# Differential attention's row factor moved into a diagonal matmul, with a reordered first stage and a first output tile by K-steps

## The edit

In attention the second map is scaled by lam and the ratio of the two row sums and added to the unscaled first map in one pass; the remaining row factor goes into a 128x128 diagonal matrix, and the transposes become ordinary matmuls with that matrix as the moving operand. In the first stage the windowed block 1 moves behind one add, the first turn of p moves ahead of the last product of pair 3 with its copy on ScalarE moved too, and two adds of the pair `PAIR_HY` move ahead of the last sums of the second transform round. The first output tile gets other PSUM banks and waits for the merged tiles one by one.

```diff
@@ buffers and banks
+        root_diag = [sB(128) for _ in range(2)]
...
+        def out_bank(j):
+            return wide(4 + 2 * (j % 2) if j else 2)
@@ TensorE, first stage
                 first_four(3)
                 filters(4)
-                last_three(3)
+                product7(3)
+                product3(3)
                 turn_p(0)
+                product4(3)
                 turn_p(1)
                 turn_p(2)
@@ TensorE, turn_pd
                     for t in range(5 if q < 4 else 1):
-                        i = nc.tensor.transpose(wide(6)[:, t * 128:(t + 1) * 128], pd[u % 2][:, t * 128:(t + 1) * 128], ident)
+                        i = mm(wide(6)[:, t * 128:(t + 1) * 128], pd[u % 2][:, t * 128:(t + 1) * 128], root_diag[u % 2], True, True)
@@ TensorE, output projection
-                pe.wait_ge(merged_ready, KD)
                 pairs_evicted(len(PAIRS))
                 for j in range(KD):
                     w = weights("out", j)
                     if j >= 2:
                         pe.wait_ge(out_read, j - 1)
                     for k in range(KD):
-                        i = wide_mm(4 + 2 * (j % 2), w[:, k * 128:(k + 1) * 128], tile(mg, k), k == 0, k == KD - 1)
+                        if j == 0:
+                            pe.wait_ge(merged_ready, k + 1)
+                        for cols in (slice(0, S), slice(S, T)):
+                            i = mm(out_bank(j)[:, cols], w[:, k * 128:(k + 1) * 128], tile(mg, k)[:, cols], k == 0, k == KD - 1)
                     i.then_inc(w_used, 1)
@@ ScalarE, first stage
                         copied(j, 5)
                         copied(j, 6)
+                    if j == 3:
+                        turned_p(0)
...
-                for j in range(3):
+                for j in range(1, JT):
                     turned_p(j)
-                turned_p(3)
@@ VectorE, first stage
                         windowed(0)
-                        windowed(1)
                     if j == 3:
                         windowed(4)
                     if j:
                         added(j, 7)
+                    if j == 2:
+                        windowed(1)
+                    if j:
                         added(j, 3)
@@ VectorE, spectra (loop over f)
                     dve.sem_inc(U_read, 1)
+                    if f == 1:
+                        added(PAIR_HY, 2)
+                        added(PAIR_HY, 7)
...
-                added(PAIR_HY, 2)
-                added(PAIR_HY, 7)
@@ VectorE, combine
                     link(V.reciprocal(st[:, 4:6], st[:, 2:4]))
-                    link(TTn(st[:, 6:7], st[:, 5:6], dcol("neglam"), MUL))
+                    do(STT(st[:, 6:7], st[:, 5:6], dcol("neglam"), st[:, 2:3], MUL, MUL))
                     if u >= 2:
                         dve.wait_ge(pT2_full, u - 1)
-                    link(TS(pd[u % 2][:, 0:w], eb[u % 2][:, T:T + w], st[:, 6:7], None, MUL))
-                    STT(pd[u % 2][:, 0:w], eb[u % 2][:, 0:w], st[:, 4:5], pd[u % 2][:, 0:w], MUL, ADD).then_inc(pd_ready, 1)
+                    link(TS(root_diag[u % 2], ident, st[:, 4:5], None, MUL))
+                    STT(pd[u % 2][:, 0:w], eb[u % 2][:, T:T + w], st[:, 6:7], eb[u % 2][:, 0:w], MUL, ADD).then_inc(pd_ready, 1)
```

More of the change, by code:

```diff
@@ L2711, in _ @@
                     dve.wait_ge(w_used, used(l, ("out", j)))
-                    z = wide(4 + 2 * (j % 2))
+                    z = out_bank(j)
                     for s, (lo_, hi_) in enumerate(((0, S), (S, T))):
```

## The program it belongs to

```python
# long convolution: filters from a small network, times a window
h = hid @ f3
h_f, h_b = h[:, :HY_W] * window, h[:, HY_W:] * window
y = x1 * long_conv_bidir(x2 * v, h_f, h_b, bias)     # u = x2 * v is "p" below
# differential attention, per head, two softmax maps
s = einsum('bqhmd,bkhmd->bhmqk', q, k) * scale
pr = softmax(s, axis=-1)
pd = pr[:, :, 0] - lam * pr[:, :, 1]
o = einsum('bhqk,bkhe->bqhe', pd, v)
# the end of a layer
merged = g_a * (y_a @ w_br[0]) + g_b * (y_b @ w_br[1]) + g_c * (y_c @ w_br[2])
x_new = x + gate * (merged @ w_out)
```

## Where the time went without the edit

| what | value |
|---|---|
| time, median of 3 runs | 2689.14 us (2686.93 to 2691.93) |
| profiled execution | 2685.29 us, span 2683.4 us |
| TensorE busy | 2482.6 us (93%) |
| VectorE busy | 1282.2 us (48%) |
| ScalarE busy | 846.4 us (32%) |
| granted clock, attention of layer 0 (408 to 484 us) | 0.88 |
| eight passes of 128x320, in most places of the first stage | 2.32 us |
| TensorE waits for VectorE line L2197 (`added`), whole span | 17.0 us in 11 waits |
| TensorE waits for VectorE line L2421 (`combine`), whole span | 24.8 us in 18 waits |

### One profiled run, no edit

One profiled execution on the slowest core, in us unless ns is written; L12 is line 12 of the kernel. 1 busy time (PEld: TensorE's weight loads), 2 busy tenths in 40 slices (PEclk: granted clock), 3 DMA queues, 4 the chain that ended last, 5 costly groups with the idle time before them and its releaser, 6 DMA issues. The chain is left out here.

```text
span 2683.4 us, 58871 instructions
## 1 busy us (share of the span) xinstructions
PE 2482.6 (93%) x25008; PEld 1702.4 (63%) x25008; DVE 1282.2 (48%) x2290; ACT 846.4 (32%) x1628; POOL 630.6 (23%) x594
## 2 busy tenths in 40 slices
PE   6999997899899999999999999979999999999999
PEld 3557664566666767677555576646666667667765
DVE  5763427463737364432157624275545464644321
ACT  3221425542434242222032224165343333322220
POOL 1232210212222222333011332202121313133320
PEclk8999998999999999999989999999999999999999
DMA  7112130101001010322541111301010101013132
GB/s 266 63 36 71 48 102 32 40 19 35 28 28 36 28 36 29 110 68 67 195 148 48 44 63 55 126 0 41 27 36 28 36 20 43 20 44 110 63 110 71
DMA packets 41994, 165.65 MB, mean 62 GB/s; under 512 B 5200, under 2 KB 5200, under 8 KB 40208
## 3 DMA queue, kind: packets, MB, share of 16 engines
q1 hardware_dynamic: 35856, 131.09, 14.3%
q0 software_dynamic: 5888, 30.87, 3.1%
HBM read 149.88 MB, written 12.06 MB: 60 GB/s over the span
## 5 line engine op out<-in xcount | busy, mean ns | idle before, releaser
L776 PE MATMUL ps<-scr 32*32 32x32 f32 (+8 forms) x17800 | 700.3, 229 | 73.6 <-issue 24.2
L776 PEld LDWEIGHTS ps<-scr 32*32 32x32 f32 (+5 forms) x17800 | 539.4, 124 | 270.2 <-issue 224.0
L776 PE MATMUL ps<-h,ring 128*128 128x320 f32 x1280 | 391.0, 451 | 9.5 <-ACT h L1715 4.7
L828 PE MATMUL ps<-x,ring 128*128 128x320 f32 x1152 | 354.4, 449 | 21.0 <-DVE scr L2197 17.0
L776 PEld LDWEIGHTS ps<-h,ring 128*128 128x128 f32 x1280 | 246.9, 197 | 117.6 <-issue 26.7
L828 PEld LDWEIGHTS ps<-x,ring 128*128 128x128 f32 x1152 | 218.9, 195 | 119.1 <-issue 42.1
L2197 DVE TENSOR_TENSOR scr<-ps,scr 128x320 f32<-128x320 f32 x168 | 81.7, 490 | 425.5 <-PE ps L776 270.6
L607 POOL TENSOR_TENSOR ring<-ring,sums 128x512 f32<-128x512 f32 x64 | 90.5, 1414 | 701.8 <-PE ps L776 612.8
L1666 ACT ACTIVATE scr<-ps 128x320 f32<-128x320 f32 x168 | 72.8, 435 | 319.7 <-PE ps L776 225.8
L828 PE MATMUL ps<-h,ring 128*128 128x320 f32 x576 | 171.4, 438 | 0.8 <-issue 0.8
L776 PE MATMUL ps<-h,sums 128*128 128x320 f32 x576 | 170.6, 436 | 0.9 <-issue 0.6
(11 more groups left out here) (317 smaller groups left out, 3115.4 us busy)
## 6 DMA issues: line engine op xcount, KB each, us to landing
ring<-in_w SPq DMA_DIRECT2D x240, 512.0 KB, 3.5
spill<-x POOLq DMA_DIRECT2D x8, 640.0 KB, 3.6
scr<-spill POOLq DMA_DIRECT2D x2, 2560.0 KB, 10.8
x<-in_x SPq DMA_DIRECT2D x1, 2560.0 KB, 16.7
yc<-in_win POOLq DMA_DIRECT2D x2, 1280.0 KB, 7.6
x<-in_x POOLq DMA_DIRECT2D x2, 1280.0 KB, 9.6
out_y<-x POOLq DMA_DIRECT2D x8, 320.0 KB, 6.6
x<-out_y POOLq DMA_DIRECT2D x2, 1280.0 KB, 10.2
```

Of the source, the lines that this page charges most:

```text
L776: return nc.tensor.matmul(out, lhsT, rhs, start=start, stop=stop)
L828: return nc.tensor.matmul(out, lhsT, rhs, start=False, stop=stop, skip_group_check=True)
```

## A guess before measuring

TensorE, busy 93% of the span, sets the end; -8.7 (pair 2), -0.6 (turn), +2.8 (stage end), -10.2 (output) and +3 (attention) sum to -13.7 us: 2675 us, range 2665 to 2685.

## Measured

New time over old: 0.9897, so faster.

The changed kernel took 2660.27 us (median of 4 runs, 2655.38 to 2671.01) beside 2690.03 us for the kernel before: a ratio of 0.9897, 95% interval 0.9873 to 0.9921, or about -27.7 us (-34 to -21). The two intervals overlap between -29 and -21 us. The prediction, -13.7 us and 2675 us with a range of 2665 to 2685, had the direction and too small a size.

What follows compares the result with a forecast made beforehand.

Steps and rivals of the forecast that it cites:

- The output wait: Output projection: the 3.39 us wait for the last merged tile and some 1.7 us of slow passes go, -10.2 us in all.
- The wait in pair 2 and the moved turn: First stage: pair 2's wait and slow product go, -8.7 us; the earlier turn of the first p tile gives -0.6.
- paid twice: TensorE: each idle gap costs its wait and then slow work, since TensorE comes back slow; no single size given.
- The moved adds at the stage's end: First-stage end: the 2.46 us wait goes, but the gap moves behind the product: +1.4 us per layer, +2.8 in all.
- Attention: Attention, eight heads: VectorE's smaller scaling saves 0.5 us a head, doubled TensorE passes cost 0.9; about +3 us in all.
- its two terms: Attention, per head: -0.5 us from VectorE's smaller scaling, +0.9 us from doubled passes ahead of scores that VectorE awaits.
- The rival explanation tested: Attention: added passes fill TensorE's idle gaps and hold the clock up; attention part about 5 us faster; no chance given.
- The other rival: Attention: doubled passes delay scores in all 32 full units by 0.65 us, some +24 us, 2696 us; no separate chance given.

## Looking back

### Why the prediction had the direction right and the size wrong

The main cause of the measured gain, 21 to 28 us by the two measurements, is that TensorE, which sets the end at 93% busy, lost idle gaps and the slow work behind them. Two are shown by runs of one part alone. Starting the first output tile by K-steps while the last merged tiles are made took the kernel from 2688.9 to 2678.7 us (-8.6 by the ratio), and cut the stretch ahead of the first output tile from 12.4 to 7.3 us in each layer. Moving one windowed block behind an add, with one turn of p moved ahead of a product, took it to 2683.5 us (-7.0). The attention part alone, where the lower clock behind such gaps went, took it to 2680.3 us (-6.2). With some 2 us back for the moved adds, as the traces have them, these sum to about -20 us. The second measurement of the whole, -21 (-29 to -13), agrees with that. The first, -28 (-34 to -21), lies 8 us beyond it; the parts' own intervals, of 4 us to either side each, allow some of that, and the rest is open (below).

**The output wait: right.** The prediction took 3.39 us of wait and 1.7 us of slow passes behind it per layer, 10.2 us in all; the traces show 5.1 and 5.0. Behind the last gating passes the first tile now starts without idle time.

**The wait in pair 2 and the moved turn: right.** Forecast -9.3 us together; the run with these two moves alone gave -7.0 (-11 to -3), and its stretch was 4.2 us shorter in layer 1. The wait of 2.68 us is gone, and the product behind it takes 2.3 us in place of 3.96, which it took at a granted clock of 0.59: the gap was indeed paid twice. The Trainium skill, "TensorE: Matmul & The Clock Gate", section "HAM oscillation — how this bites in real kernels", describes waits for transfers after which TensorE goes on at a reduced clock. The trace agrees, with its 2.68 us of wait and 3.96 for 2.32, though this wait is for VectorE and shorter than those of that section.

**The moved adds at the stage's end: right in place, not shown in the time.** Two adds were moved ahead of VectorE's last sums so that the product that waits for them can start at once. The prediction held that removing that wait wins nothing, because the inverse transform behind it waits for VectorE's last product anyway. So it is: the wait of 2.46 us became one of 3.92 us one step later, and the transform took 5.73 us, where it took 4.06 in the kernel before. Four stretches of two profiles give the move a cost of 0.7 to 2.0 us per layer, 1.1 on average. The forecast of 1.4 fits that, but no row that the prediction names gives it, so its closeness is in part luck. By the times, 2664.0 with and 2662.2 us without, it can't be told from nothing.

**Attention: wrong, the step that failed.** The prediction let the smaller scaling save 0.5 us a head, set +0.9 against it for the doubled passes, and so added +3 us for eight heads. Measured, the part gains 6.2 us (2.7 to 9.9). What failed is that this sum had no term for the clock: the prediction's own rule that a gap of TensorE is paid twice was used for the other three places, and in attention the slow work behind the gaps was put at nothing. At the full clock its two terms alone would have made a head slower: it takes 17.25 us in the old code, 16.86 with the smaller scaling alone and 18.23 with both changes, so that the scaling saves 0.4 us (0.2 beside the doubled passes) and the passes cost 1.4, more than forecast.

The clock gave that back. Of the 12 whole heads traced with the old code 8 ran at a granted clock of 0.91 and took 18.06 to 18.83 us: in each TensorE idled 1.91 us for VectorE, and slow passes followed, as a turn of 1.33 us in place of 0.77. With the smaller scaling the wait is 1.58 us, or 1.40 with the doubled passes too, and all 20 whole heads ran at the full clock. The smaller scaling with single transposes so shortened a head by 1.2 us on average (18.03 to 16.86), more than twice the 0.5 forecast, and the kernel by 7.8 us (2.4 to 13.2). With both changes a whole head comes out about even (18.03 to 18.23). What was gained in the traced attention lies in the parts ahead of the two whole heads (25.4 to 24.4 us on average) and behind them (33.4 to 32.8), where the clock rose too: behind them it was 0.90 in all six stretches of the old code and 1.00 in five of eight with both changes.

That the low clock went with the shorter waits is shown by these counts. That the wait's length decides is not, for the same 1.91 us had no slow work behind them in 4 of the 12. Nor do the traces hold the whole gain: the attention stretch became 1.2 us shorter per layer (94.8 to 93.7, where 1.5 longer was forecast), some 2.4 us of the 6.2. Over the part's 12 runs the mean granted clock was 0.973 beside 0.966 before; where the rest of the time went is open.

The rival explanation tested, that the added passes fill TensorE's gaps and pay by holding the clock up, fell as far as passes alone go: transposes issued twice left the clock of attention at 0.88 and 0.92 (0.90 before) and made the kernel 7.0 us slower. The other rival, that the doubled passes delay the scores in all full units and bring the time to 2696 us, did not come about either: at the full clock they cost 1.2 to 1.4 us a head, about 10 us in eight heads where 24 were feared. Whether ordinary passes differ from transposes in what they do to the clock was not isolated.

**What stays open.** The first four runs gave 2660.3 us, some 8 us better than the sum of the parts. In the changed kernel's first profile TensorE reached the second weight pair at 62.8 us, 3.9 us ahead of the kernel before and ahead of anything that was changed; in the second profile of the same kernel it was 68.0 us, 1.3 us behind. The scan, not touched, differs by up to 8 us between these three profiles. So the excess is within what unchanged stretches vary, and no mechanism of the change is shown for it.

### What to carry to other kernels

On an engine that sets the end, price a gap with the slow work behind it, and look one step on: if the next instruction waits for the same engine, moving the wait wins nothing. Do that in every place where the engine waits, and not only where one gap is large: in attention the slow work behind waits below 2 us, left out of the sum, was enough to turn its sign. Where two changes meet, run the four corners, and compare periods at the same granted clock before comparing means: here that split a saving of 1.2 us a head into 0.4 of shorter work and 0.8 of clock. And where unchanged stretches vary by some us between executions, an effect of a quarter of a per cent needs many runs, or many stretches, and not one trace.

### What the runs showed of the hardware

Unchanged code varied more than expected, and by the clock: the same attention stretch took 91.4 us at a granted clock of 0.94 in one layer and 96.2 us at 0.88 in the other, in one execution of a kernel that does not touch it. At one clock the chip repeats itself closely: sixteen heads with both attention changes, in four executions, took 18.22 to 18.24 us at 1.00, and four with the old code 17.24 to 17.25, while eight more of the same old code took 18.06 to 18.83 at 0.91. The mean granted clock of a whole execution is a poor measure of time: the attention part alone had 0.975 in a span of 2684.6 us, the output part alone 0.970 in 2676.9. A f32 transpose is one record and an ordinary f32 matmul two, and the passes of either start 0.11 us apart at full speed: ten transposes of one turn started within 1.0 us, and a turn of ten passes from five matmuls took 1.35 to 1.38 us, its last pass's own length included.

The start itself varies. TensorE's first input products, by time, in two executions of the same changed kernel:

```profile
42.94 19.57 PE L780 MATMUL ps<-h,ring 128*128 128x320 f32 x64 [0.45 <-DMA ring<-in_w]
62.82 2.39 PE L780 MATMUL ps<-h,ring 128*128 128x320 f32 x8 [0.30 <-PE ps L780]
```

```profile
47.82 19.85 PE L780 MATMUL ps<-h,ring 128*128 128x320 f32 x64 [5.60 <-DMA ring<-in_w]
67.97 2.39 PE L780 MATMUL ps<-h,ring 128*128 128x320 f32 x8 [0.30 <-PE ps L780]
```

They begin 4.9 us apart; the second waits 5.60 us for its weights' transfer, the first 0.45.
